# Second pass over U in the expert stage: the two groups of gathered rows placed together at the end of each period

### What does this kernel compute?

```python
def one_block(i):                      # xs: tokens, ei: chosen experts, gi: their gates
    act = jax.nn.gelu(jnp.einsum('td,thkd->thk', xs, peer_u[ei]))
    return jnp.einsum('thk,thkd->td', gi * act, peer_v[ei])
```

### Which lines change?

The four `late` blocks, `spread` and `pick` of a period keep their order. Both halves of the gather move behind `pick` of the next group, one directly behind the other. Nothing is added or left out, and the other engines' programs, the buffers and the semaphores stay as they are.

```diff
                 pick(0)
                 for n in range(32):
                     late(4 * n)
-                    gather(n, 0)
                     late(4 * n + 1)
                     spread(n + 1)
                     late(4 * n + 2)
-                    gather(n, 1)
                     late(4 * n + 3)
                     if n < 31:
                         pick(n + 1)
+                    gather(n, 0)
+                    gather(n, 1)
                 for k in range(RING):
                     pe.wait_ge(drained[k], r0 + 2 * N)
                 pick(32)
```

### What does the profiler show before the change?

The page is one execution under the profiler, slowest core; times in us unless marked ns, Lnnn a source line. Parts: engine busy times, 40 slices in busy tenths (PEclk is TensorE's granted clock), DMA queues, the critical chain, the costliest instruction groups (busy, mean ns, idle before and its releaser), DMA issues. The chain is left out here.

```text
span 3159.9 us, 49147 instructions
## 1 busy us (share of the span) xinstructions
PE 2878.9 (91%) x19974; PEld 2265.0 (72%) x19974; DVE 830.4 (26%) x2604; ACT 333.9 (11%) x870; POOL 525.7 (17%) x590
## 2 busy tenths in 40 slices
PE   8999988888999957998999999999999999877777
PEld 7886877766544446886899999998888888643233
DVE  2124665537300020112161651001111111122222
ACT  1012100015300110112012111100000000000000
POOL 0000000000000021000000000013333333366664
PEclk9999998857899978998999999999999999977777
DMA  5443330015066287434467878889999999999997
GB/s 205 146 146 120 135 128 1 7 53 188 27 194 203 89 272 216 145 153 198 146 225 275 294 273 299 333 332 414 414 414 414 414 414 410 357 350 360 358 348 284
DMA packets 184631, 770.75 MB, mean 244 GB/s; under 512 B 20721, under 2 KB 52082, under 8 KB 138258
## 3 DMA queue, kind: packets, MB, share of 16 engines
q1 hardware_dynamic: 90146, 473.67, 41.0%
q0 software_dynamic: 78480, 285.25, 23.6%
q10 hardware_dynamic: 15840, 9.44, 1.1%
HBM read 758.81 MB, written 17.85 MB: 246 GB/s over the span
## 5 line engine op out<-in xcount | busy, mean ns | idle before, releaser
L2118 POOL DMA_INDIRECT tail<-in_peer_v,rows x528 | 496.4, 940 | 1429.8 <-DVE rows L2382 756.0
L2158 PEld LDWEIGHTS ps<-xT,ring 128*128 128x128 f32 x4096 | 483.3, 190 | 54.5 <-issue 54.5
L2158 PE MATMUL ps<-xT,ring 128*128 128x136 f32 x4096 | 504.2, 281 | 1.3 <-issue 1.3
L2131 PE MATMUL ps<-xT,ring 128*128 128x128 f32 x4096 | 462.9, 276 | 4.6 <-issue 4.4
L2131 PEld LDWEIGHTS ps<-xT,ring 128*128 128x128 f32 x4096 | 461.2, 193 | 5.9 <-issue 5.9
L2204 PE MATMUL ps<-tail,W 128*32 128x512 f32 x2112 | 312.4, 721 | 58.9 <-DMA tail<-in_peer_v,rows 47.6
L1218 PE MATMUL ps<-pages,head 128*128 128x512 f32 x512 | 225.5, 596 | 0.8 <-PEq L1006 0.8
L2204 PEld LDWEIGHTS ps<-tail,W 128*32 128x32 f32 x2112 | 63.4, 124 | 223.1 <-issue 135.3
L2408 DVE TENSOR_SCALAR hot<-ps,con 128x512 f32<-128x512 f32 x66 | 49.5, 751 | 550.6 <-PE ps L2172 271.9
L2412 DVE SCALAR_TENSOR_TENSOR junk<-con,jT,ps 128x128 f32<-128x128 f32 x264 | 76.1, 344 | 426.1 <-PE ps L2185 286.8
L1218 PEld LDWEIGHTS ps<-pages,head 128*128 128x128 f32 x512 | 95.4, 190 | 119.7 <-issue 119.7
(11 more groups left out here) (508 smaller groups left out, 2917.1 us busy)
## 6 DMA issues: line engine op xcount, KB each, us to landing
ring<-in_peer_u SPq DMA_DIRECT2D x256, 1024.0 KB
ring_in<-in_w_in SPq DMA_DIRECT2D x48, 1024.0 KB
pages<-in_k_pages SPq DMA_DIRECT2D x128, 384.0 KB, 3.7
head<-in_w_out SPq DMA_DIRECT2D x16, 1024.0 KB
ring<-in_peer_wq SPq DMA_DIRECT2D x16, 1024.0 KB
tail<-in_peer_v,rows POOLq DMA_INDIRECT x528
o_win<-in_win SPq DMA_DIRECT2D x2, 4088.0 KB
vpages<-in_slc_v SPq DMA_DIRECT2D x56, 128.0 KB, 3.3
```

The lines of the kernel that those rows point to most:

```text
L2118: pool.indirect_dma_start(out=bufs[u % BUFS][:, c, :], out_offset=None, in_=table, in_offset=bass.IndirectOffsetOnAxis(ap=rows[:, t:t + 1] ...
L2131: mm = pe.matmul(ps[:, k, 0:P], ring[:, k, c * P:(c + 1) * P], hf[:, c, 0:P], start=(c == 0), stop=(c == KC - 1))
L2158: mm = pe.matmul(ps[:, j % 2, 0:TB], ring[:, k, c * P:(c + 1) * P], hf[:, c, P:T], start=(c == 0), stop=(c == KC - 1))
```

### How long did it take before?

| what | before |
|---|---|
| median of three runs | 3172.8 us (3172.16 to 3176.41) |
| the profiled execution | 3161.82 us, span 3159.9 us |
| TensorE matmul busy | 2878.9 us, 91% of the span |
| `late`, L2158 | 4096 matmuls, 504.2 us |
| `gather`, L2204 | 2112 matmuls, 312.4 us |
| loads of U in both passes | 256 of 1024 KB |
| indirect loads of V | 528, issued by GpSimd |

### Did it help?

New time over old: 1.0296, so slower.

The changed kernel takes 3268.93 us (median of 9 runs, 3257.3 to 3279.3), against 3172.48 us before (10 runs): a ratio of 1.0296, 95% interval 1.0277 to 1.0315, or about 96 us more. The prediction was 3165 us.

What follows compares the result with a forecast made beforehand. The prediction took TensorE, without idle time, and the almost equally full DMA engines as limits of the second pass; about 10 us saved at joins, less 2 to 3 us, left about 8: 3165 us, range 3153 to 3184.

Steps and rivals of the forecast that it cites:

- joins between blocks: Second pass, TensorE: two block handovers become one, and a gather follows a gather; 0.3 us in each of 32 periods, about 10 us.
- late rows: Second gather: prefetch of V runs dry in some periods and TensorE waits; 2 to 3 us taken back from the 10.
- the buffers of V that come free in pairs: Second pass: a half-group has about one period less its issue time to land, where before it had one and a half.
- strongest way to the other side: Second half's rows late every period: 1 us wait in each of 32, ending near 3195 us; chance of slower 0.24.

### Why was the prediction wrong?

The prediction forecast 3165 us, from about 10 us less for joins between blocks, 2 to 3 us of which would be lost to late rows. The kernel took 3268.93 us, 96 us more than before.

**The main cause, which the prediction did not have.** The two gathers side by side free two buffers at nearly the same time, so GpSimd issues eight indirect DMAs in one run of 9.6 us, where before there were two runs of four, of 4.7 us, with a pause of 5 to 6 us. During such a run TensorE's semaphore updates are posted late, and in a long run TensorE then stops in the middle of matmuls that wait for nothing that the profile shows. With the order of the changed kernel kept and the run split in two by one wait on GpSimd, the kernel took 3179.22 us, which is not told apart from the kernel before (ratio 1.0026, 0.9997 to 1.0055). With the order of the kernel before kept and its loads put into runs of eight, it took 3241.64 us, 2.4% more (the kernel before took 3165.7 us on that chip). So it is the long run of issues, brought about by the new place of the gathers, and not that place itself. With the same eight issues moving half the bytes the kernel still took 3210.44 us (ratio 1.0122), with the DMA engines at 286 GB/s.

**The step that failed** is the one on the buffers of V that come free in pairs. The prediction drew only the shorter landing time of the rows from it, and priced a wait for them in front of the second gather, at 2 to 3 us in all. It did not ask what the engine that is released by the pair would do, and what that collides with: the stop behind eight issues in one run was no term of its sum, without a reason for leaving it out. That stop measured about 2.4 us a period, with the clock drop behind it 3.5 us in the mean. The wait that was priced measured nothing: in the changed kernel no gather waits for rows, and of 56.5 us of idle time in front of TensorE's matmuls in the second pass all but 0.9 us carries "issue" as its reason.

**Where the 90 us of the second pass went.** A period (four `late` blocks, one `spread`, one `pick` and two gathers) was, gather to gather, 20.10 us before in 28 of 31; in the changed kernel it is 22.1 to 22.3 us or 23.8 to 23.9 us (two of 31 apart), 23.2 in the mean, but 19.76 us with the run split, where nothing waits for rows. So the long run costs about 2.4 us a period, which is the stop, and in most periods 1.6 us more. That second part is the clock. After the stop the granted clock falls. Windows of one period of the changed kernel, from the two `late` blocks behind the gathers on (start:end, length; busy PE, PEld, DVE, ACT, POOL; clock, DMA share, GB/s):

```profile
2431.60:2439.10 7.50, 7.50 (x67) 7.43 (x64) 0.00 (x0) 0.27 (x1) 5.67 (x7) 1.00 0.93 309
2439.10:2441.70 2.60, 0.68 (x7) 0.39 (x6) 0.00 (x0) 0.01 (x1) 0.81 (x1) 1.00 1.01 392
2442.80:2446.20 3.40, 3.40 (x17) 3.40 (x16) 0.00 (x0) 0.00 (x0) 0.00 (x0) 0.50 1.00 416
2446.20:2450.00 3.80, 3.80 (x35) 3.80 (x34) 0.00 (x0) 0.28 (x1) 0.00 (x0) 1.00 1.01 404
```

TensorE is busy for 0.68 of 2.60 us, then gets 0.50 of its clock, 1.2 GHz, for 3.4 us: 17 matmuls in that time, against 35 in the 3.8 us behind it. The second pass has 68.3 us at half clock, so about 34 us lost; the kernel before had none. "TensorE: Matmul & The Clock Gate" of the Trainium skill (Part 1, The HAM clock gate) tells of the same two levels, the lower one as the state that activity releases; this trace agrees, with 0.50 in the stretch behind the stop and 1.00 in the busy one after it. The sum: 23.2 less 19.76 us is 3.5 us, in 31 periods 107 us, of which 34 are the clock and some 73 the stop; 11 us are saved at the joins, and 96 us remain (the 96 us between the medians are another figure, which holds the rest of the kernel too). The pass itself, from the first `late` matmul to the last, grew by 89.8 us only, since in the new order the last two gathers (3.6 us) stand behind it, and since the pass before had some 3.6 us of waits and stops of its own (its periods are 20.22 us in the mean).

**What was right.** The joins: 19.76 us against 20.10 us, 0.34 us in each of 32 periods, 11 us; the prediction had 0.3 and 10. It shows only where the stop is taken away. The late rows are there too, once the stop is gone, and where the prediction put them: with the run split, TensorE's matmuls waited 14.6 us for rows, 13 times and each time in front of the second gather, more than the 2 to 3 us that were set down. That size belongs to the split kernel: its wait on GpSimd puts off the loads of the first halves, which go out some 9 us ahead of those of the next second half. Gather to gather it took 20.42 us in the mean against 20.22 before. So this order, with the run split in this way, brought nothing even without the stop.

**What the trace before had shown.** In the first pass over U, where there is no gather, GpSimd fills the three buffers with a run of twelve issues, 1966.21 to 1980.94 us. Two windows of the kernel before, the first and the second part of it:

```profile
1964.50:1975.50 11.00, 11.00 (x99) 10.95 (x98) 1.16 (x10) 1.16 (x3) 7.16 (x8) 1.00 0.89 327
1975.50:1983.30 7.80, 3.28 (x10) 2.24 (x9) 0.00 (x0) 0.00 (x0) 4.22 (x5) 0.65 1.01 405
```

TensorE issues 99 matmuls in the first 11 us and 10 in the 7.8 us behind them, and the clock falls; one semaphore update comes 8 us late. Those are the same signs, once. A second place lies in the second pass of the kernel before, where GpSimd once issues seven in one run (the first at 2629.59 us):

```profile
2629.59 0.94 POOL L2118 DMA_INDIRECT tail<-in_peer_v,rows  x1 [8.57 <-issue]
...
2638.20 0.51 PE L2158 MATMUL ps<-xT,ring 128*128 128x136 f32 x3 [0.36 <-issue]
...
2639.63 0.28 PE L2158 MATMUL ps<-xT,ring 128*128 128x136 f32 x1 [0.91 <-issue]
```

`pick` issues its last matmul at 2634.32 us and its update stands at 2638.92, TensorE stops in a `late` block, and that period takes 22.82 us instead of 20.10. The prediction's strongest way to the other side, a wait of 1 us for rows in each period and an end near 3195 us, had the right direction, but by another mechanism and at less than a third of the price.

**What stays open.** Why a run of issues holds back TensorE's updates: GpSimd's writing of the descriptors, the engines' reading of them, or the first packets. Halving the bytes takes the lateness of the first `late` block from 3.2 to 1.7 us in most periods, and the stop from 2.4 to about 1.9 us, so bytes have a part in both, in the stop the smaller one; the number of rows per issue was not tried. That the late updates bring the stop about is not shown: in the kernel before, `spread`'s update is about 1.8 us late in most periods, beside a run of four issues, and TensorE does not stop. Nor is it settled how far TensorE gets before it stops. "TensorE: Matmul & The Clock Gate" of the Trainium skill gives the engine a queue depth of 64 in its table of specs; in the changed kernel about 32 matmuls and 32 weight loads follow the one whose update is late before the stop, which agrees, but in the run with the old order it comes within the first few instructions of the gather behind that block, where an earlier update, of `pick`, was already 0.4 to 1.2 us late in most periods, but in time in seven of 32.

### What carries over to other kernels?

When work is reordered on a full engine, follow every buffer that it frees to the engine that refills it, and see what that engine now does at one stretch: here eight indirect DMAs in a row instead of four and four. Look through the trace before for a place where that longer stretch already happens once; it shows the price (here one run of seven, in a period of 22.82 us instead of 20.10). If an order is wanted whose buffers come free together, one wait on the issuing engine that splits the run may take the cost away (3179 us instead of 3269), at the price of later loads.

### What did the runs show of the hardware?

- Beside a run of indirect DMA issues on GpSimd (1.24 us from one to the next, 128 rows each) TensorE's semaphore updates come late: those of `late` blocks by 0.6 to 0.7 us in most runs of four of the kernel before, by 3.2 to 4.0 us in 28 of 31 runs of eight of the changed kernel, by 1.7 us in 25 of 31 with half the bytes. ScalarE and SyncE, which wait for them, start as late (2438.83 and 2438.97 us for an update at 2438.81).
- In the runs of eight with the full bytes TensorE then starts its instructions about 0.7 or 1.4 us apart, in matmuls without any wait that the profile shows, about 2.4 us a period.
- In the changed kernel a stop of some 2 us was followed by 3.4 us at half clock 20 times, while the run with the old order and runs of eight, with gaps between parts of a gather, kept the full clock throughout.
